# A hybrid decoder layer on eight cores: LayerNorm 2 stored from the residual buffer, four down blocks held back, the last down in two halves

## The chip, the cores and the metric

The kernel runs on the 8 cores of one Trainium2 chip, in two dies of four. Each core computes 4096 of the 4 x 8192 tokens; the cores exchange nothing. The metric is the device time in microseconds of the slowest core. A core has five engines with queues of their own: TensorE (PE), VectorE (DVE), ScalarE (ACT), GpSimd (POOL) and SyncE (SP), which only issues transfers. Transfers are also issued from ACT's and POOL's queues. An instruction whose wait is not met holds up everything behind it in its queue.

## The reference, cut to what matters

```python
p = x @ w_in     # columns: B_a | C_a | v_a | val_b | gate_b | g_a | g_b, 1024 each
y_a = (B_a * conv3(C_a * v_a)) @ w_out_a
u   = silu(layernorm(conv31(val_b * sigmoid(gate_b)) + bias)) @ w_out_b
mix = (sigmoid(g_a) * y_a + sigmoid(g_b) * u) @ w_o
x1  = layernorm(alpha * x + mix)                                  # LayerNorm 1
x2  = layernorm(alpha * x1 + relu(x1 @ w_up)**2 @ w_down)         # LayerNorm 2, the output
```

Here w_up is 1024 x 4096 and w_down 4096 x 1024. Both convolutions are causal and depthwise. Inputs and output are float32; the matmuls run in bf16.

## The kernel before, in words

Channels lie on the partitions and tokens along the free side. A core works in 8 passes of 512 tokens (T = 512, NPASS = 8, i = 0 to 7). A tile of 128 channels by 512 tokens is one step of an engine, and 1024 channels are eight of them (e_ or j = 0 to 7).

Ahead of the passes, stage F computes the gated input of the wide convolution for all tokens and puts it into DRAM (u0d). Each pass i then runs, in TensorE's order: S3 (eight chunks of four groups of eight matmuls: two gates and the two output projections, merged into M), the mix with w_o (64 matmuls; DVE adds alpha * x, ACT squares, POOL sums the squares in sumQ, DVE sums the values in sumS), S1A of the next pass (24 groups of eight), up (32 groups of eight; ACT makes relu and the square h), and down (eight blocks e_ of 32 matmuls). The wide convolution of the next pass (32 matmuls of 32 columns a tile) is put between these stages by hand. Pass 7, the last, has no S1A.

**LayerNorm over the partitions.** DVE makes bf16 sums (sbf), two matmuls with a matrix of 1/1024 (ones) spread mean and mean square over all partitions, and ln_finalize makes mu and rstd. ln_center then has two steps per tile, subtract mu and multiply by rstd, into one of three rotating buffers tt (NTT = 3). The function that it leaves behind (fin) is the ACT step with scale and shift. `take` issues tasks and keeps one or two fins back; `ln_flush` issues what is left. LayerNorm 1 has ln1_apply, the LayerNorm inside the mixer lnc_apply, LayerNorm 2 ln2_apply.

LayerNorm 2 of pass i runs in S3 of pass i+1: `take(ln2_tasks, ...)` issues two tasks at chunk 1 and one at each later chunk, on POOL. Its fin writes the result into tt[r] again and stores from there on ACT's queue, so that the next use of tt[r] waits for the store's landing. Behind the tasks on POOL stand, in passes 1 and 2, conversions of weights from float32 to a bf16 copy in DRAM (`convert`, at chunks 1 and 5). Behind the fins on ACT stand the loads of x tiles 6 and 7 for the mix (`xload`), then the mix's squares.

The residual lives in res (RES); in pass 7 the mix writes into u instead, so that the down of pass 6 may still be under way in res.

**Order around the last pass.** LATE = 3: of the eight down blocks of pass 6, blocks 0 to 4 run in pass 6, 5 to 7 after the mix of pass 7. After block 5 (late_each) stand the ones-matmuls of LayerNorm 1 and all its eight tasks, divided between DVE and POOL; their output bx feeds the up stage. The ones-matmuls of LayerNorm 2 of pass 6 follow after two groups of that up stage (up_each, f == 1), and its tasks run on POOL beside the up stage. lnc_apply for pass 7 runs beside the down of pass 6: two tasks after each block from block 1 on.

**The last down.** down_part runs eight blocks of 32 matmuls with 512 columns; block 0 is divided after 26 matmuls, so that it starts before the last h is there. ln2_last then works on all eight tiles, on DVE and POOL, in place in u, and stores on SP.

**Weights.** A block is 128 x 4096 bf16, 1 MB. `seq` lists every use of a block in order; four slots wsl (NS = 4) hold blocks, and w_next issues the load three uses ahead, on SP as soon as the use before has freed the slot (on POOL, converting, at first uses). PSUM has eight banks in rotation.

Dependencies are kept by name: an instruction waits for the last writer of what it reads, and for the readers of what it overwrites.

Of the kernel before, what the change touches and what calls it, by code (L numbers as in the profile page):

```python
# [17 lines left out]
T = 512  # L18
# [107 lines left out]
def build_nc():  # L126
# [12 lines left out]
    with ExitStack() as st:  # L139
# [46 lines left out]
        osem = [S.new_sem(f"o{i}") for i in range(NTT)]  # L186
# [5 lines left out]
        wasem = S.new_sem("wa")  # L192
        bsem = [S.new_sem(f"b{i}") for i in range(4)]

        LATE = 3
        seq = [A0 + k for k in range(6)]
        for i in range(NPASS):
            seq += [S30 + k for k in range(8)] + [WO0, WO0 + 1]
            if i < NPASS - 1:
                seq += [A0 + k for k in range(6)]  # L200
            else:
                seq += [DN0 + k for k in range(8 - LATE, 8)]
            seq += [UP0 + k for k in range(8)]
            seq += [DN0 + k for k in range(8 - LATE if i == NPASS - 2 else 8)]
        wstate = {"next_load": 0, "use": 0}
        occ = []
        seen = {}
# [181 lines left out]
        class Stats:  # L389
# [4 lines left out]
            def take(self, n, val, valid, sqv, sqid, eng="dve"):  # L394
                k = self.k
                if n == 0:
                    self.first = (val, valid, sqv, sqid)
                elif n == 1:
                    v0, i0, s0, q0 = self.first
                    tten(eng, sumQ[k][:], s0, sqv, ALU.add, reads=[q0, sqid], writes=[("sumQ", k)])  # L400
                    add(sumS[k][:], v0, val, reads=[i0, valid], writes=[("sumS", k)])
                elif n < 7:
                    tten(eng, sumQ[k][:], sumQ[k][:], sqv, ALU.add, reads=[("sumQ", k), sqid],
                         writes=[("sumQ", k)])
                    add(sumS[k][:], sumS[k][:], val, reads=[("sumS", k), valid], writes=[("sumS", k)])
# [76 lines left out]
        def ln2_apply(i, R, e_, eng="pool"):  # L482
            buf, bid = R
            r = ln_center(eng, buf[:, e_, :], (bid, e_), 1)
            def fin():
                act(tt[r][:], tt[r][:], AF.Identity, reads=[("tt", r), "cst"], writes=[("tt", r)],
                    bias=pv[:, 6, e_:e_ + 1], scale=pv[:, 5, e_:e_ + 1])
                S.dma("act", osem[r], yblk[i, :, e_, :], tt[r][:],
                      reads=[("tt", r)], writes=[("y", i, e_)])
            return fin  # L490

        def ln2_last(i, R):
            buf, bid = R
            eng = ["pool" if e_ % 3 == 2 else "dve" for e_ in range(7)] + ["pool"]

            def sub(e_):
                tten(eng[e_], buf[:, e_, :], buf[:, e_, :], mu[1][:], ALU.subtract,
                     reads=[(bid, e_), ("mu", 1)], writes=[(bid, e_)])

            order = [0, 2, 1, 5, 3, 7, 4, 6]  # L500
            for e_ in (0, 2, 1, 5, 3):
                sub(e_)
            for n, e_ in enumerate(order):
                if e_ in (7, 4, 6):
                    sub(e_)
                tten(eng[e_], buf[:, e_, :], buf[:, e_, :], rstd[1][:], ALU.mult,
                     reads=[(bid, e_), ("rstd", 1)], writes=[(bid, e_)])
                act(buf[:, e_, :], buf[:, e_, :], AF.Identity, reads=[(bid, e_), "cst"],
                    writes=[(bid, e_)], bias=pv[:, 6, e_:e_ + 1], scale=pv[:, 5, e_:e_ + 1])
                S.dma("sp", osem[n % NTT], yblk[i, :, e_, :], buf[:, e_, :],  # L510
                      reads=[(bid, e_)], writes=[("y", i, e_)])

        ln_fin = []

# [144 lines left out]
        def down_part(es, R, st_, each=None):  # L659
            rbuf, rid = R  # L660
            for e_ in es:
# [17 lines left out]
                if each is not None:  # L679
                    each(e_)  # L680

        S.dma("sp", csem[4], ident4, ident4_d, writes=["ident4"])
        S.dma("sp", csem[0], cwb, cwb_d, writes=[("sq", 1)])
        S.dma("pool", xasem, xbf[0][:, 0:4, :], xblk[2, :, 0:4, :], writes=["x0a"])
# [64 lines left out]
        for i in range(NPASS):  # L749
            last = i == NPASS - 1  # L750
            for e_ in range(6):
                xload(i, e_)

            def s3_each(j, i=i, last=last):
                if not last and j in (1, 3, 5):
                    conv(i + 1, j // 2, stC)
                if not last and i > 0:
                    if j == 0:
                        stD.finish(1)
                    else:  # L760
# [12 lines left out]
            stM = stC if last else stD  # L773
            stage_mix(i, M, R, stM)
            if not last:
                ln1_tasks = [(lambda e_=e_, R=R: ln1_apply(R, e_)) for e_ in range(8)]
                for j in range(8):
                    stage_S1A(i + 1, False, j)
                    if j == 0:
                        stM.finish(0)  # L780
                    else:
                        take(ln1_tasks, 2 if j < 3 else 1)
                    if i in (1, 2) and j == 1:
                        convert((UP0 if i == 1 else DN0 + 2) + 2)
                    if j in (2, 5):
                        conv(i + 1, 3 + j // 4, stC)
                take(ln1_tasks, 8)
                ln_flush()
            else:
                def late_each(e_, stM=stM, R=R):  # L790
                    if e_ == 8 - LATE:
                        stM.finish(0)
                        for k in range(8):
                            take([lambda k=k: ln1_apply(R, k, "pool" if k % 3 == 2 else "dve", True)], 1)
                        ln_flush()
                down_part(range(8 - LATE, 8), RES, stD, late_each)
# [12 lines left out]
            if last:  # L809
                ln_flush()  # L810
                down_part(range(8), R, stD)
                stD.finish(1)
                ln2_last(i, R)
            else:
                lnc_tasks = [(lambda j=j: lnc_apply(j)) for j in range(8)]

                def d_each(e_, i=i):
                    if e_ == 0:
                        stC.finish(0)
                    elif i < NPASS:  # L820
# [10 lines left out]
        S.final_wait("act", [(k, S.dma_cnt[k]) for k in osem])  # L831

        with nc.Block() as block:
            @block.tensor
# [92 lines left out]
```

How the kernel before makes its waits and increments, by code:

```python
    def emit(self, eng, e):  # L116
        for waits, fn, inc in self.streams[eng]:
            for k, v in waits:
                e.wait_ge(self.sems[k], v)
            if fn is None:
                continue
            ins = fn(e)
            if inc is not None:
                ins.then_inc(self.sems[inc[0]], inc[1])
```

## Time and profile before

| | us |
|---|---|
| median of 3 runs | 2259.0 (2255.71 to 2650.49) |
| the profiled execution | 2274.43 |
| its span, core 5, the slowest | 2272.9 |
| spans of the eight cores | 2234.3 to 2272.9 |
| TensorE busy in it | 2177.8 (96%) |
| DVE, ACT, POOL busy | 868.8 (38%), 902.2 (40%), 634.5 (28%) |

Times in the rows below count from the first instruction of the core. A wait is put down to the semaphore that came last. Durations of matmuls are from start to modelled end; the distance of two starts in a full stream is shorter.

### The profile page before, as it was taken

The numbers are of one execution on the slowest core, as the hardware profiler recorded it, in microseconds if no ns is written. First come the engines' busy times: TensorE is split into PE (matmuls) and PEld (weight loads), VectorE is DVE, ScalarE is ACT, GpSimd is POOL, SyncE is SP. The second block draws the span as 40 slices with busy tenths as digits, with TensorE's granted clock in tenths as the row PEclk, the third lists the DMA queues.
The fourth block names the chain that finished last, engine by engine and source line by source line (L and its number), as shares of the span: only waits on it lengthen the run. The fifth ranks groups of instructions, "written<-read, shape, count | busy, mean of one in ns | idle before, by whom it ended". The sixth has DMA issues, their size and how long they took to land.

```text
span 2272.9 us, 33255 instructions; the slowest of 8 cores (2234.3 to 2272.9 us)
## 1 busy us (share of the span) xinstructions
PE 2177.8 (96%) x11568; PEld 965.6 (42%) x11568; DVE 868.8 (38%) x1199; ACT 902.2 (40%) x1422; POOL 634.5 (28%) x538
## 2 busy tenths in 40 slices
PE   6999999999979889899999999999999999999896
PEld 3444444444434334344444444444444444444342
DVE  2121362722346023651356134803381237322604
ACT  1111231364325523354335533563346334642552
POOL 1000040514234042522343143404350426030321
PEclk9999888999989999999999999999999999999998
DMA  9997659799867997775876557655666556445352
GB/s 154 137 150 140 155 150 163 227 171 165 226 183 171 202 223 201 204 199 136 249 222 179 164 168 218 179 167 176 193 192 169 179 171 206 140 148 185 130 185 74
DMA packets 107827, 400.68 MB, mean 176 GB/s; under 512 B 13712, under 2 KB 54928, under 8 KB 68752
## 3 DMA queue, kind: packets, MB, share of 16 engines
q1 hardware_dynamic: 82656, 291.53, 42.2%
q0 software_dynamic: 14640, 88.15, 23.7%
q10 hardware_dynamic: 10368, 18.88, 2.5%
q8 instruction: 95, 1.56, 0.3%
q14 instruction: 68, 0.56, 0.1%
HBM read 432.07 MB, written 58.79 MB: 216 GB/s over the span
## 4 chain that ended last, share of the span: by engine, by line
PE 82%; DMA 9%; DVE 4%; issue 1%; POOL 1%; ACT 1%; SPq 0%; ACTq 0%; DVEq 0%; POOLq 0%
PE ps L274 78%; PE ps L426 5%; DMA wbf<-wsl 3%; DMA wsl<-wblk 2%; DMA yblk<-tt 2%; DVE sgt L297 1%; DMA h<-wblk 1%; POOL sumQ L284 1%; DMA u0d<-cvb 1%; POOL tt L284 1%; DVE cvb L284 0%; DVE tt L284 0%; DVE sumS L284 0%; DMA wsl<-wbf 0%; DVE u L284 0%
## 5 line engine op out<-in xcount | busy, mean ns | idle before, releaser
L274 PE MATMUL ps<-xbf,wsl 128*128 128x512 bf16 x2624 | 615.3, 388 | 7.0 <-DMA wsl<-wbf 3.6
L274 PE MATMUL ps<-bx,wsl 128*128 128x512 bf16 x2560 | 574.3, 382 | 19.1 <-DMA wsl<-wblk 11.9
L274 PE MATMUL ps<-h,wsl 128*128 128x512 bf16 x2496 | 544.9, 380 | 7.1 <-DMA wsl<-wblk 7.1
L280 ACT ACTIVATE tA<-ps 128x512 f32<-128x512 f32 x448 | 265.0, 594 | 462.4 <-PE ps L274 437.6
L274 PEld LDWEIGHTS ps<-xbf,wsl 128*128 128x128 bf16 x2624 | 256.3, 99 | 334.8 <-issue 71.6
L274 PEld LDWEIGHTS ps<-bx,wsl 128*128 128x128 bf16 x2560 | 249.9, 98 | 330.6 <-issue 42.0
L274 PEld LDWEIGHTS ps<-h,wsl 128*128 128x128 bf16 x2496 | 244.6, 98 | 303.5 <-issue 10.4
L284 POOL TENSOR_TENSOR tt<-tt,rstd 128x512 f32<-128x512 f32 x178 | 244.8, 1376 | 97.5 <-ACT rstd L280 74.7
L284 POOL TENSOR_TENSOR tt<-res,mu 128x512 f32<-128x512 f32 x112 | 157.6, 1407 | 384.3 <-DMA yblk<-tt 225.4
L284 POOL TENSOR_TENSOR tt<-u,mu 128x512 f32<-128x512 f32 x66 | 90.9, 1377 | 567.9 <-ACT mu L280 515.2
L274 PE MATMUL ps<-xbf,h 128*128 128x512 bf16 x1024 | 232.3, 389 | 17.2 <-DMA h<-wblk 16.9
L280 ACT ACTIVATE sq<-res 128x512 f32<-128x512 f32 x112 | 69.6, 629 | 343.1 <-DVE res L297 299.8
L284 DVE TENSOR_TENSOR tA<-ps,tA 128x512 f32<-128x512 f32 x128 | 87.8, 691 | 298.4 <-PE ps L274 255.9
L280 ACT ACTIVATE h<-tA 128x512 bf16<-128x512 f32 x256 | 161.1, 629 | 24.3 <-ACT tA L280 0.8
L274 PEld LDWEIGHTS ps<-xbf,h 128*128 128x128 bf16 x1024 | 101.1, 100 | 144.9 <-issue 43.5
L284 DVE TENSOR_TENSOR sumQ<-sumQ,sq 128x512 f32<-128x512 f32 x80 | 64.5, 807 | 243.0 <-ACT sq L280 243.0
L297 DVE SCALAR_TENSOR_TENSOR res<-res,ps 128x512 f32<-128x512 f32 x56 | 38.5, 688 | 303.1 <-PE ps L274 303.1
L297 DVE SCALAR_TENSOR_TENSOR sgt<-cvb,cwa_s,sgt 128x512 f32<-128x512 bf16 x128 | 141.3, 1104 | 14.2 <-DVE sgt L297 0.9
L426 PE MATMUL ps<-rep,cwrep 128*32 128x512 bf16 x2048 | 127.1, 392 | 4.2 <-DMA rep<-u0d 4.2
L274 PE MATMUL ps<-apre,wsl 128*128 128x512 bf16 x512 | 123.2, 384 | 0.6 <-DVE apre L284 0.6
L280 ACT ACTIVATE sgt<-ps 128x512 f32<-128x512 f32 x64 | 38.1, 597 | 185.7 <-PE ps L274 185.7
L280 ACT ACTIVATE bx<-tt,pv_s 128x512 bf16<-128x512 f32 x128 | 99.9, 804 | 20.4 <-POOL tt L284 12.6
(68 smaller groups left out, 1159.7 us busy)
## 6 DMA issues: line engine op xcount, KB each, us to landing
wsl<-wbf SPq DMA_DIRECT2D x218, 1024.0 KB, 6.2
wsl<-wblk POOLq DMA_DIRECT2D x38, 1024.0 KB, 14.8
rep<-u0d SPq DMA_DIRECT2D x256, 135.0 KB, 4.2
wbf<-wblk POOLq DMA_DIRECT2D x16, 1024.0 KB, 23.0
wbf<-wsl SPq DMA_DIRECT2D x16, 1024.0 KB, 16.6
yblk<-tt ACTq DMA_DIRECT2D x56, 256.0 KB, 6.1
xbf<-xblk POOLq DMA_DIRECT2D x13, 1024.0 KB, 15.3
xft<-xblk POOLq DMA_DIRECT2D x32, 256.0 KB, 6.7
```

The lines of the kernel that those rows point to most:

```text
L274: last = e.matmul(bank_ap, lhsT=l, rhs=r, start=(start and idx == 0), stop=(stop and idx == n - 1))
L280: S.op("act", lambda e: e.activation(out=out, in_=in_, func=func, bias=bias, scale=scale), reads=reads, writes=writes)
L284: S.op(eng, lambda e: e.tensor_tensor(out=out, in0=in0, in1=in1, op=op), reads=reads, writes=writes)
L297: S.op("dve", lambda e: e.scalar_tensor_tensor(out=out, in0=in0, scalar=scalar, in1=in1, op0=op0, op1=op1), reads=reads, writes=writes)
L426: last = e.matmul(ps[b][32 * g:32 * g + 32, :], lhsT=cwrep[:, j, g * KS + k, :], rhs=rep[r][:, g, 4 * k:4 * k + T], start=(k == 0), stop=( ...
```

## The change

Three things are changed. First, ln2_apply's ACT step writes the result into the residual buffer, and the store goes out from there. Second, LATE is 4: blocks 4 to 7 of pass 6's down run after the mix of pass 7, with LayerNorm 1 after block 4; lnc_apply of pass 7 gets three tasks per block. Third, the down of pass 7 is done in two halves of 256 tokens by a new function, down_halves: blocks 0 to 7 for the first half, then 0 to 7 for the second with the weights loaded again. LayerNorm 2 of the first half runs on POOL and ACT beside the second half's matmuls, that of the second half on DVE and ACT at the end; stores go out on SP. ln2_last is gone, and block 0 is no longer divided.

```diff
-        LATE = 3
+        LATE = 4
...
+        seq += [DN0 + k for k in range(8)]
...
         def ln2_apply(i, R, e_, eng="pool"):
             def fin():
-                act(tt[r][:], tt[r][:], AF.Identity, reads=[("tt", r), "cst"], writes=[("tt", r)],
+                act(buf[:, e_, :], tt[r][:], AF.Identity, reads=[("tt", r), "cst"], writes=[(bid, e_)],
                     bias=pv[:, 6, e_:e_ + 1], scale=pv[:, 5, e_:e_ + 1])
-                S.dma("act", osem[r], yblk[i, :, e_, :], tt[r][:],
-                      reads=[("tt", r)], writes=[("y", i, e_)])
+                S.dma("act", osem[e_], yblk[i, :, e_, :], buf[:, e_, :],
+                      reads=[(bid, e_)], writes=[("y", i, e_)])
...
+        def down_halves(i, R):
+            rbuf, rid = R
+            H = T // 2
+            col = (slice(0, H), slice(H, T))
+            m_, r_, k = mu[1], rstd[1], 1
+            def chunk(e_, hf):
+                c = col[hf]
+                uid = ("uh", e_, hf)
+                s = w_next(DN0 + e_)
+                b = nb()
+                mm(ps[b][:, 0:H], [(wsl[s][:, kc * 128:(kc + 1) * 128], h[:, kc, c]) for kc in range(32)],
+                   reads=[("wsl", s)] + [("h", kc) for kc in range(32)], writes=[("ps", b)])
+                stt(rbuf[:, e_, c], rbuf[:, e_, c], ALPHA, ps[b][:, 0:H], ALU.mult, ALU.add,
+                    reads=[(rid, e_), uid, ("ps", b)], writes=[uid])
+                rel(b)
+                q = rt("sq", 2)
+                act(sq[q][:, 0:H], rbuf[:, e_, c], AF.Square, reads=[uid], writes=[("sq", q)])
...
+            def finish(hf):
...
+            for e_ in range(8):
+                chunk(e_, 0)
+            for e_ in range(8):
+                chunk(e_, 1)
+                if e_ == 0:
+                    finish(0)
+                else:
+                    for k_ in ([0, 1] if e_ == 1 else [e_]):
+                        sub(k_, 0, "pool")
+                        scale(k_, 0, "pool")
+                        out(k_, 0)
+            finish(1)
+            for e_ in range(3):
+                sub(e_, 1, "dve")
+            for e_ in range(8):
+                scale(e_, 1, "dve")
+                if e_ + 3 < 8:
+                    sub(e_ + 3, 1, "dve")
+                out(e_, 1)
...
                 ln_flush()
-                down_part(range(8), R, stD)
-                stD.finish(1)
-                ln2_last(i, R)
+                down_halves(i, R)
...
-                        take(lnc_tasks, 2)
+                        take(lnc_tasks, 3 if i == NPASS - 2 else 2)
```

In chunk the sums follow as in Stats.take, all on DVE and 256 columns wide. finish is the two ones-matmuls and ln_finalize on one half; sub and scale are the two steps of ln_center, in place; out is the ACT step and the store of 128 KB on SP.

## Rows read from the trace of the kernel before

**Rows 1.** The cores: span, and mean granted clock as a share of 2.4 GHz.
```profile
core 5: 2272.9 us, clock 0.971
```
**Rows 2.** Waits over the whole span, cores 5 and 1: us in total, times, longest.
```profile
POOL tt L284 <- DMA yblk<-tt: 225.4, 29, 21.1
PE ps L274 <- DVE sbf L284: 20.6, 6, 11.3
...
PE ps L274 <- DVE sbf L284: 21.0, 7, 10.8
```
**Rows 3.** Timeline of TensorE in S1A of passes 1, 2, 6: start, us, [idle before].
```profile
676.39 0.59 PE L274 MATMUL ps<-sbf,ones 128*128 128x512 bf16 x1 [11.26 <-DVE sbf L284]
...
678.75 13.18 PE L274 MATMUL ps<-xbf,wsl 128*128 128x512 bf16 x48
...
947.13 12.12 PE L274 MATMUL ps<-xbf,wsl 128*128 128x512 bf16 x48
...
1902.97 10.52 PE L274 MATMUL ps<-xbf,wsl 128*128 128x512 bf16 x48
```
**Rows 4.** Stretches: us, busy PE, PEld, DVE, ACT, POOL, granted clock, DMA share, GB/s.
```profile
678.00:684.00 6.00, 5.63 (x14) 2.09 (x15) 5.46 (x10) 0.15 (x1) 1.35 (x1) 0.50 0.00 0
...
2137.80:2142.00 4.20, 4.18 (x11) 1.53 (x12) 3.27 (x7) 1.44 (x2) 0.00 (x0) 0.55 0.01 2
```
**Rows 5.** Timeline of POOL and ACT's queue at the mix of pass 1.
```profile
656.83 1.26 POOL L284 TENSOR_TENSOR tt<-res,mu 128x512 f32<-128x512 f32 x1 [21.14 <-DMA yblk<-tt]
...
665.10 1.14 ACTq L101 DMA_DIRECT2D apre<-xblk x2
```
**Rows 6.** Output stores, 600 to 680 us, then 1000 to 2090 us.
```profile
DMA to landing us min/median/max: 5.3/9.1/22.7
...
DMA to landing us min/median/max: 2.5/5.8/13.5
```
**Rows 7.** Timeline of the last down and the end, all engines.
```profile
2195.35 55.42 PE L274 MATMUL ps<-h,wsl 128*128 128x512 bf16 x256
...
2196.30 0.63 ACT L280 ACTIVATE h<-tA 128x512 bf16<-128x512 f32 x1
...
2254.95 1.35 ACT L280 ACTIVATE rstd<-rstd 128x512 f32<-128x512 f32 x2 [0.89 <-DVE rstd L297]
...
2258.79 5.09 DVE L284 TENSOR_TENSOR u<-u,rstd 128x512 f32<-128x512 f32 x3
...
2266.77 0.81 ACT L280 ACTIVATE u<-u,pv_s 128x512 f32<-128x512 f32 x1 [0.57 <-DVE u L284]
```
**Rows 8.** Timeline of TensorE, S3 and up of pass 7.
```profile
2046.83 1.89 PE L274 MATMUL ps<-bx,wsl 128*128 128x512 bf16 x8 [1.49 <-ACT bx L280]
...
2118.05 13.98 PE L274 MATMUL ps<-h,wsl 128*128 128x512 bf16 x64
2137.82 6.98 PE L274 MATMUL ps<-bx,wsl 128*128 128x512 bf16 x23 [5.79 <-ACT bx L280]
```
**Rows 9.** Timeline of POOL in pass 6's down, of DVE at the held blocks.
```profile
2030.14 1.27 POOL L284 TENSOR_TENSOR tt<-u,mu 128x512 f32<-128x512 f32 x1 [6.34 <-ACT bx L280]
...
2139.45 0.68 DVE L297 SCALAR_TENSOR_TENSOR res<-res,ps 128x512 f32<-128x512 f32 x1
...
2142.17 0.68 DVE L297 SCALAR_TENSOR_TENSOR res<-res,ps 128x512 f32<-128x512 f32 x1
...
2143.67 0.69 DVE L284 TENSOR_TENSOR sbf<-sumQ,sq 128x512 bf16<-128x512 f32 x1
```
**Rows 10.** Narrow steps: TensorE's timeline in stage F; DVE's groups by form.
```profile
189.49 0.56 PE L274 MATMUL ps<-xhbf,h 128*128 128x32 bf16 x16
...
L297 DVE SCALAR_TENSOR_TENSOR cvb<-xft,ps 128x32 bf16<-128x32 f32 x8 | 1.4, 180 | 0.0
```
**Rows 11.** Transfers 2150 to 2250 us (packets, MB, share); core 0's stretch.
```profile
q1 hardware_dynamic: 1692, 12.29, 36.0%
...
440.00:480.00 40.00, 40.00 (x233) 17.73 (x231) 7.28 (x13) 26.61 (x45) 3.76 (x7) 1.00 1.02 173
```

More of the change, by code:

```diff
@@ L185, in build_nc @@
         xfsem = [S.new_sem(f"xf{i}") for i in range(8)]
-        osem = [S.new_sem(f"o{i}") for i in range(NTT)]
+        osem = [S.new_sem(f"o{i}") for i in range(8)]
+        lsem = [S.new_sem(f"l{i}") for i in range(8)]
         csem = [S.new_sem(f"k{i}") for i in range(5)]
@@ L485, in fin @@
             def fin():
-                act(tt[r][:], tt[r][:], AF.Identity, reads=[("tt", r), "cst"], writes=[("tt", r)],
+                act(buf[:, e_, :], tt[r][:], AF.Identity, reads=[("tt", r), "cst"], writes=[(bid, e_)],
                     bias=pv[:, 6, e_:e_ + 1], scale=pv[:, 5, e_:e_ + 1])
-                S.dma("act", osem[r], yblk[i, :, e_, :], tt[r][:],
-                      reads=[("tt", r)], writes=[("y", i, e_)])
-            return fin
[L492 to L511, printed above, removed]
+                S.dma("act", osem[e_], yblk[i, :, e_, :], buf[:, e_, :],
+                      reads=[(bid, e_)], writes=[("y", i, e_)])
+            return fin
         ln_fin = []
@@ L680, in down_part, with sub, scale, out @@
                     each(e_)
+        def down_halves(i, R):
[16 more added lines that the diff above has]
+                if e_ == 0:
+                    chunk.first = q
+                elif e_ == 1:
+                    add(sumS[k][:, c], rbuf[:, 0, c], rbuf[:, 1, c], reads=[("uh", 0, hf), uid],
+                        writes=[("sumS", k)])
+                    add(sumQ[k][:, c], sq[chunk.first][:, 0:H], sq[q][:, 0:H],
+                        reads=[("sq", chunk.first), ("sq", q)], writes=[("sumQ", k)])
+                elif e_ < 7:
+                    add(sumS[k][:, c], sumS[k][:, c], rbuf[:, e_, c], reads=[("sumS", k), uid],
+                        writes=[("sumS", k)])
+                    add(sumQ[k][:, c], sumQ[k][:, c], sq[q][:, 0:H], reads=[("sumQ", k), ("sq", q)],
+                        writes=[("sumQ", k)])
+                else:
+                    add(sbf[0][:, c], sumS[k][:, c], rbuf[:, e_, c], reads=[("sumS", k), uid],
+                        writes=[("sbf", 0)])
+                    add(sbf[1][:, c], sumQ[k][:, c], sq[q][:, 0:H], reads=[("sumQ", k), ("sq", q)],
+                        writes=[("sbf", 1)])
+            def finish(hf):
+                c = col[hf]
+                bm, be = nb(), nb()
+                for r, b in ((0, bm), (1, be)):
+                    mm(ps[b][:, 0:H], [(ones[:, :], sbf[r][:, c])], reads=[("sbf", r), "ones"],
+                       writes=[("ps", b)])
+                mid, rid_ = ("mu", 1, hf), ("rstd", 1, hf)
+                act(m_[:, c], ps[bm][:, 0:H], AF.Copy, reads=[("ps", bm), ("mu", 1)], writes=[mid])
+                act(r_[:, c], ps[bm][:, 0:H], AF.Square, reads=[("ps", bm), ("rstd", 1)], writes=[rid_])
+                stt(r_[:, c], ps[be][:, 0:H], EPS, r_[:, c], ALU.add, ALU.subtract,
+                    reads=[("ps", be), rid_], writes=[rid_])
+                act(r_[:, c], r_[:, c], AF.Ln, reads=[rid_], writes=[rid_])
+                act(r_[:, c], r_[:, c], AF.Exp, reads=[rid_], writes=[rid_], scale=-0.5)
+                rel(bm, be)
+            def sub(e_, hf, eng):
+                c = col[hf]
+                tten(eng, rbuf[:, e_, c], rbuf[:, e_, c], m_[:, c], ALU.subtract,
+                     reads=[("uh", e_, hf), ("mu", 1, hf)], writes=[("uh", e_, hf)])
+            def scale(e_, hf, eng):
+                c = col[hf]
+                uid = ("uh", e_, hf)
+                tten(eng, rbuf[:, e_, c], rbuf[:, e_, c], r_[:, c], ALU.mult,
+                     reads=[uid, ("rstd", 1, hf)], writes=[uid])
+            def out(e_, hf):
+                c = col[hf]
+                uid = ("uh", e_, hf)
+                act(rbuf[:, e_, c], rbuf[:, e_, c], AF.Identity, reads=[uid, "cst"], writes=[uid],
+                    bias=pv[:, 6, e_:e_ + 1], scale=pv[:, 5, e_:e_ + 1])
+                S.dma("sp", lsem[e_], yblk[i, :, e_, c], rbuf[:, e_, c],
+                      reads=[uid], writes=[("y", i, e_, hf)])
+            for e_ in range(8):
+                chunk(e_, 0)
+            for e_ in range(8):
+                chunk(e_, 1)
+                if e_ == 0:
+                    finish(0)
+                else:
+                    for k_ in ([0, 1] if e_ == 1 else [e_]):
[10 more added lines that the diff above has]
+                out(e_, 1)
@@ L830, in build_nc @@
                 ln_flush()
-        S.final_wait("act", [(k, S.dma_cnt[k]) for k in osem])
+        S.final_wait("act", [(k, S.dma_cnt[k]) for k in osem + lsem])
         with nc.Block() as block:
```

## The prediction

> **What bounds the kernel now.** I read the busy shares first, then the cores, the waits, the timeline of TensorE, and last the timelines of the other engines where TensorE stands idle. TensorE is busy 96% of the span, so a gain can only come from the places where it waits, from its clock, or from the ends. Core 5 has the longest span and is the one profiled [rows 1]. The table of waits names two things that the change touches [rows 2]. POOL waits 225.4 us for output stores to leave the three tt buffers. TensorE waits 20.6 us for the bf16 sums (sbf) that feed a LayerNorm's ones-matmuls. The second is on TensorE's own path; the first counts only where it causes the second. A third, TensorE's waits for bx in passes 6 and 7, is seen in part 2.
>
> The timeline of TensorE tells where the 20.6 us lie [rows 3]. In passes 1 and 2 the ones-matmuls of LayerNorm 1 come late, the first by 11.26 us; in pass 6 the same place has no idle. Of the 20.6 us, 2.1 are at the very end of the kernel, so 18.5 us belong to passes 1 and 2. The wait has a second price: after it the granted clock is 0.50, its lower level of 1.2 GHz [rows 4], and the next 48 matmuls take 13.18 us in pass 1 and 12.12 us in pass 2 where a clean pass takes 10.52 [rows 3]: 2.7 + 1.6 = 4.3 us more. On core 1 the waits for sbf are 21.0 us [rows 2], so this is no oddity of core 5.
>
> Why they are late is seen on POOL and ACT in pass 1 [rows 5]. POOL's seventh LayerNorm 2 task starts only at 656.8, after 21.1 us of waiting for a store to leave tt. ACT's output step waits for POOL, and queued behind it on ACT are the two last x loads and all squares of the mix: the x loads go out at 665.1. TensorE had reached its ones-matmul at 676.39 - 11.26 = 665.1.
>
> **Part 1, stores from the residual buffer.** Per output tile the count stays one ACT activation and one 256 KB store. tt is now free when ACT has read it, so POOL's wait on stores is gone. Before, task k waited for the landing of store k-3; now it waits for ACT's step k-3, which stands ahead of it in ACT's order. Eight tasks of two 1.3 us operations fit into the eight chunks of S3, 6.9 us each, and POOL's weight conversions, which stand behind the tasks in its queue, go out earlier too. ACT's last three steps and the two x loads then follow S3's end directly. What is late next: the mix overwrites res, so its DVE step e now waits for the landing of store e. On DVE the later steps and sums queue behind it, and TensorE waits for these. S3 of pass 1 ended at about 665.1 - 5.2 - 13.8 = 646.1 (three groups and 64 matmuls at 0.216 us). Stores 5, 6 and 7 should go out between 645.5 and 648.2, the x loads by 649.2; steps 6 and 7 are ready on TensorE at 658.2 and 659.9. So a landing of up to 10.7 us costs nothing. In these 80 us stores landed in 5.3 to 22.7 us, median 9.1; in the clean passes the median is 5.8, the longest 13.5 [rows 6]. By the median nothing is lost, by the longest 12 us in pass 1. I take 3 us lost in pass 1, 2 in pass 2, and 2 of the clock's 4.3: gain 18.5 + 4.3 - 7 = 15.8 us, between 5 (landings of 20 us) and 22.8. In passes 3 to 6 I take nothing, since 5.8 is far below 10.7.
>
> **Part 2, four down blocks held back.** A down block is 55.42/8 = 6.9 us of TensorE [rows 7] and only moves, from pass 6 into the section after the last mix. There TensorE had idled 5.79 us for bx, and its next 23 matmuls took 6.81 us instead of 23 x 0.216 = 4.97 at the slower clock [rows 4, 8]: 7.6 us, all covered by one block more. Late next is the ones-matmul of LayerNorm 2 of pass 6, which comes after two up groups. All residual steps of the held blocks stand on DVE behind LayerNorm 1, whose end at 2139.45 does not move [rows 9]. Before, two steps followed, the second 2.72 us behind the first, with the last sum done at 2144.4, 2.2 us after it starts [rows 9]. Three steps bring the sums to 2139.45 + 2 x 2.72 + 2.2 = 2147.1. TensorE gets there at 2118.05 + 3 x 6.91 + 23 x 0.216 = 2143.75. So 3.4 us of idle come back, and I add 0.8 for the clock (0 to 1.6). In pass 6, S3 begins a block earlier and needs bx at 2046.83 - 1.49 - 6.9 = 2038.4 [rows 8]. There POOL had stood from 2023.8 for 6.34 us, with three of eight tasks done, until ACT emptied tt [rows 9], because only two tasks were issued per block; with three, ACT's first step moves a block earlier. Then five tasks of 2.8 us, 2.2 us of waiting behind the square of block 2, and ACT's last step of 0.8 end at 2040.8: a wait of 2.4 us where it was 1.49. Sum: 7.6 - 3.4 - 0.8 - 0.9 = 2.5 us gained, between -2 (no help from three tasks) and 7.
>
> **Part 3, the last down in halves.** It removes 256 matmuls of 512 columns and adds 512 of 256, with twice the weight loads into the array and 16 instead of 8 block transfers. A 512-column matmul takes 0.216 us [rows 7], 213.3 ns of columns at 2.4 GHz and 2.6 ns more; with the same rest a half takes 109.2 ns, and 512 of them 55.9 us against 55.3: 0.6 lost. The trace has no 256-column matmul. The nearest on the other side are the 32-column ones, each with a new 128x128 weight: 16 take 0.56 us with the end of the last, at most 35 ns each [rows 10], so loading weights does not bind. A straight line between 35 and 216 ns gives 119.5 ns, 5.9 us lost: bounds 0 and 5.9.
>
> Block 0 was split so that it could begin before the last h was squared. Undivided it waits: that square ends at 2196.93 where TensorE began at 2195.35 [rows 7], 1.65 us with the semaphore. Two more ones-matmuls cost 0.25 us.
>
> Transfers: block n+3 is asked for when block n-1 ends, so 13 blocks, 13.6 MB, must pass in 15 x 3.45 = 51.8 us, 263 GB/s. The weight queue moved 12.29 MB in 36.0% of 100 us, which is 341 GB/s while it moved; at the other end, core 0 moved 173 GB/s at full DMA share in pass 0, with conversions among it [rows 11]. At 341 nothing is lost, at 173 the passage takes 78.6 us and 27 are lost. The first row is the same transfer on the same queue, and I take 1 us. The stores of the first half stand on SP ahead of weight issues, but block 13, the first behind them, is asked for some 7.7 us ahead of its use.
> The Trainium skill speaks against this edit: DMA: Bandwidth & Descriptors (Specifications) gives a core about 358 GB/s of HBM when both cores of a pair stream. Blocks at 1.05 MB per 3.45 us and 1 MB of stores over the second half would ask for 304 + 38 = 342 GB/s, so by the page the margin is 5% and the wait about nothing, where the slow row would make it 27 us. No run here shows both cores of a pair streaming.
>
> Tail: from the last matmul at 2250.8 to the end were 22.1 us. DVE's multiplies ran 1.7 us each beside POOL [rows 7], against 0.68 for a step without POOL [rows 9], and the last ACT step ended at 2267.58 [rows 7], 16.8 us after the matmul; 5.3 us followed. Now only the second half remains, without POOL. A 256-column DVE step lies between the 0.18 us of 32 columns [rows 10] and 0.68, on the line at 0.42. The chain to rstd (5.5 us, to 2256.3 [rows 7]) shrinks to about 3.9, with the first three subtractions beside it to 4.2; then 13 steps on DVE, 5.5, and 0.6 for ACT: 10.3 us, plus 5.1: 15.4. Gain 6.7 us, between 3 and 9.5. The first half's LayerNorm lies on POOL and ACT under the second half's 28 us of matmuls.
> Sum of part 3: 6.7 - 0.6 - 1.65 - 0.25 - 1 = 3.2 us, between -28 and 7.
>
> **Sum.** 15.8 + 2.5 + 3.2 = 21.5 us of the profiled execution's 2274.4, so 2252.9. That execution is 15 us above the median of 2259.0, and another core waited as long for the same [rows 2]. For the core that sets a median run I take 21, and predict 2238 us.
>
> **Rivals.** (a) The wait moves: stores of passes 1 and 2 land as late as 20 us, DVE's residual steps wait for them, and part 1 gives 5 us, not 15. For it speak the 21 us waits [rows 2, 5]; against it that stores and conversions go out earlier, at a less crowded time. 2259 - 5 - 6 = 2248.
> (b) The other side: the last down becomes bound by its transfers, at the 173 GB/s of pass 0, and loses 27 us instead of 1. 2259 - 21 + 26 = 2264. It decides below about 185 GB/s, where 13.6 MB take 22 us over the 51.8. For it: all cores reload blocks at about the same time. Against: the queue's 341 GB/s.
> (c) All three parts at their good ends: stores in time, clock kept, tail 9 us shorter, about 31 us: 2228.
> (d) The change does not do what it says: conversions crowd the weight loads just as much once POOL is earlier, TensorE waits for wsl instead, and part 1 gives nothing. Then 2259 - 6 = 2253.
>
> **How the numbers follow.** Forecast 0.48, (a) 0.22, (b) 0.09, (c) 0.13, (d) 0.08. The forecast's own range is 2230 to 2247. The range that leaves out about 2 in 10 is 2224 to 2259. 2% of this kernel is 45 us, about what a measurement can tell from no change. Faster by that would need more than every good end together: 0.04. Slower by it needs (b) at a rate well below its row's: 0.02. Within: 0.94.
>
> **What would show it.** Right: no POOL wait on yblk; in passes 1 and 2 TensorE's idle before the ones-matmuls of LayerNorm 1 under 4 us each; an idle of about 3.4 us before the ones-matmul after the second up group of pass 7, and none before that up stage; 256-column matmuls at 109 ns; the end 15 to 16 us after the last matmul of down. Wrong: DVE's res steps in the mix waiting for yblk<-res (a); TensorE waiting for wsl in the last down, with weight landings above 10 us (b); waits for wsl in passes 1 and 2 grown by what sbf lost (d).

## The result, and the profile after

The changed kernel took **2238.1 us** (median of 6 runs, 2233.0 to 2240.5). Its ratio to the kernel before is **0.9905, 95% interval [0.9893, 0.9918]**, 21 us less, which is well inside 2%. (Runs in which the cores of one die showed a lower granted clock are left out of every ratio and of the times below; beside this one they were three of six of the kernel before, and the other three took 2255.7 to 2259.0.) The time and the sum of the prediction were met. Its three terms were not: the first was too large, the second did not exist, the third was too small.

The profiled execution took 2234.9 us, with core 1 the slowest at 2233.3 us. Lines have moved by two: matmuls are L276, ACT steps L282, two-operand steps on DVE and POOL L286, the residual steps L299.

Waits of core 1 over the whole span (us in total, times, longest):

```profile
POOL tt L286 <- ACT res L282: 168.2, 36, 12.1
...
PE ps L276 <- DVE sbf L286: 8.9, 6, 2.9
...
DVE res L299 <- DMA apre<-xblk: 7.6, 2, 4.7
```

POOL's wait for stores [rows 2] is gone; POOL now waits for ACT's step on the tile in res, up to 12.1 us at a time, and no core has a row of TensorE waiting for POOL. TensorE's wait for sbf on this core fell from 21.0 us [rows 2] to 8.9, and 4.8 of those lie in pass 7 and at the end, seen below. The third line is DVE's residual steps waiting for the x tiles that use apre as a buffer. In the kernel before this wait was longer on this core:

```profile
DVE res L297 <- DMA apre<-xblk: 20.7, 4, 13.7
```

On no core of the changed kernel does a row show DVE waiting for `yblk<-res`.

TensorE in S1A of passes 1 and 2 on core 1 (start, us, [idle before]):

```profile
649.67 0.38 PE L276 MATMUL ps<-sbf,ones 128*128 128x512 bf16 x1 [2.37 <-DVE sbf L286]
650.27 0.58 PE L276 MATMUL ps<-sbf,ones 128*128 128x512 bf16 x1 [0.23 <-DVE cvb L304]
650.65 12.05 PE L276 MATMUL ps<-xbf,wsl 128*128 128x512 bf16 x48
...
911.14 0.38 PE L276 MATMUL ps<-sbf,ones 128*128 128x512 bf16 x1 [1.68 <-DVE sbf L286]
911.75 0.38 PE L276 MATMUL ps<-sbf,ones 128*128 128x512 bf16 x1 [0.23 <-DVE cvb L304]
911.96 10.52 PE L276 MATMUL ps<-xbf,wsl 128*128 128x512 bf16 x48
```

On this core the idle in pass 1, 10.77 us before, is 2.37 us now; that in pass 2, 2.89 and 2.88 us ahead of the two ones-matmuls before, is 1.68 us. After the shorter one the 48 matmuls take the 10.52 us of a clean pass; after the longer one 12.05, so part of the clock's loss stays. The longest such idle on any core is 4.50 us, on core 7 in pass 2.

The same core in pass 7:

```profile
2010.55 1.89 PE L276 MATMUL ps<-bx,wsl 128*128 128x512 bf16 x8 [3.03 <-ACT bx L282]
...
2102.49 5.13 PE L276 MATMUL ps<-bx,wsl 128*128 128x512 bf16 x23
2110.53 0.38 PE L276 MATMUL ps<-sbf,ones 128*128 128x512 bf16 x1 [2.92 <-DVE sbf L286]
2111.31 0.59 PE L276 MATMUL ps<-sbf,ones 128*128 128x512 bf16 x1 [0.40 <-DVE sbf L286]
2111.69 51.91 PE L276 MATMUL ps<-bx,wsl 128*128 128x512 bf16 x233
2165.16 31.60 PE L276 MATMUL ps<-h,wsl 128*128 128x256 bf16 x288 [1.56 <-ACT h L282]
2196.59 0.38 PE L276 MATMUL ps<-sbf,ones 128*128 128x256 bf16 x2
2196.81 24.62 PE L276 MATMUL ps<-h,wsl 128*128 128x256 bf16 x224
```

The 5.79 us before the up stage [rows 8] are gone (the second line has no wait). In their place stand 3.03 us for bx in S3, where 1.49 were, and 2.92 + 0.40 us for the sums. From 2165.16 to 2196.59, 288 matmuls of 256 columns start 109.1 ns apart, and none waits for a weight block.

The end, DVE and ACT of core 1, and the weight loads during the last down (xcount, KB each, median us to landing):

```profile
2224.10 1.09 DVE L286 TENSOR_TENSOR u<-u,mu 128x256 f32<-128x256 f32 x3
...
2228.66 1.09 DVE L286 TENSOR_TENSOR u<-u,rstd 128x256 f32<-128x256 f32 x3
2228.78 2.07 ACT L282 ACTIVATE u<-u,pv_s 128x256 f32<-128x256 f32 x4 [0.35 <-DVE u L286]
```

```profile
wsl<-wbf SPq DMA_DIRECT2D x13, 1024.0 KB, 6.6
```

The last down matmul ends at 2221.43, the last ACT step at 2230.85, the span at 2233.3: a tail of 11.9 us where 22.1 were. Three narrow DVE steps take 1.09 us in a row, about 0.335 us from one start to the next, where the multiplies of before took 1.7 us each [rows 7].

One engine more takes part in the end. Each engine closes its program with an instruction DRAIN, and the program ends when all have done so. POOL's DRAIN, in the kernel before on core 5 and in the changed one on core 1 (ns min/median/max, start in us):

```profile
L833 POOLq DRAIN  x1: 10862/10862/10862, 2261.8 to 2261.8; - x1
```
```profile
L902 POOLq DRAIN  x1: 10269/10269/10269, 2211.6 to 2211.6; - x1
```

In both it ends 9.3 us after POOL's last step. Before, POOL's last step ended 9.5 us before the end of the span, so that on all eight cores its DRAIN ended last, 0.23 us before the end; ACT, which waits for the last store to land, had been through 2.8 us earlier. In the changed kernel POOL's last step ends 20 to 21 us before the end and its DRAIN 11 to 12 us before, and ACT's wait for the last store ends last.

### The profile page after: what moved, and what is told of

Read it like the earlier page. It is cut to its first block, busy times and chain, and to the rows that moved or that the text cites. A ratio compares the mean times of both kernels' runs of the same rounds, so it can differ in the third digit from the quotient of the medians.

```text
span 2233.3 us, 33915 instructions; the slowest of 8 cores (2212.2 to 2233.3 us)
## 1 busy us (share of the span) xinstructions
PE 2152.4 (96%) x11826; PEld 984.9 (44%) x11826; DVE 858.4 (38%) x1228; ACT 908.4 (41%) x1442; POOL 644.4 (29%) x548
## 3 DMA queue, kind: packets, MB, share of 16 engines
q0 software_dynamic: 14640, 88.15, 23.8%
## 4 chain that ended last, share of the span: by engine, by line
PE 79%; DMA 12%; DVE 5%; issue 2%; ACT 1%; POOL 1%; SPq 0%; ACTq 0%; DVEq 0%; POOLq 0%
PE ps L276 74%; DMA wbf<-wsl 6%; PE ps L428 4%; DVE sgt L299 2%; DMA wsl<-wbf 2%; DMA apre<-xblk 1%; DMA wsl<-wblk 1%; DMA h<-wblk 1%; DMA u0d<-cvb 1%; DVE sumS L286 1%; POOL tt L286 0%; DVE cvb L286 0%; SPq L109 0%; DVE tt L286 0%; DVE cvb L304 0%
## 5 line engine op out<-in xcount | busy, mean ns | idle before, releaser
L276 PE MATMUL ps<-xbf,wsl 128*128 128x512 bf16 x2624 | 601.1, 382 | 14.2 <-DMA wsl<-wbf 8.1
L276 PE MATMUL ps<-bx,wsl 128*128 128x512 bf16 x2560 | 571.4, 381 | 12.3 <-DMA wsl<-wblk 9.3
L276 PE MATMUL ps<-h,wsl 128*128 128x512 bf16 (+1 forms) x2752 | 546.6, 360 | 11.2 <-DMA wsl<-wblk 6.2
L282 ACT ACTIVATE tA<-ps 128x512 f32<-128x512 f32 x448 | 264.9, 594 | 451.4 <-PE ps L276 421.7
L276 PEld LDWEIGHTS ps<-xbf,wsl 128*128 128x128 bf16 x2624 | 253.4, 98 | 332.6 <-issue 40.2
L276 PEld LDWEIGHTS ps<-h,wsl 128*128 128x128 bf16 x2752 | 269.6, 98 | 284.7 <-issue 17.1
L276 PEld LDWEIGHTS ps<-bx,wsl 128*128 128x128 bf16 x2560 | 249.4, 98 | 321.2 <-issue 26.7
L286 POOL TENSOR_TENSOR tt<-tt,rstd 128x512 f32<-128x512 f32 x178 | 246.9, 1387 | 95.6 <-ACT rstd L282 72.6
L286 POOL TENSOR_TENSOR tt<-res,mu 128x512 f32<-128x512 f32 x112 | 162.5, 1451 | 326.1 <-ACT res L282 168.2
L286 POOL TENSOR_TENSOR tt<-u,mu 128x512 f32<-128x512 f32 x66 | 91.9, 1392 | 545.9 <-ACT mu L282 500.3
L276 PE MATMUL ps<-xbf,h 128*128 128x512 bf16 x1024 | 225.8, 382 | 16.8 <-DMA h<-wblk 16.8
L282 ACT ACTIVATE sq<-res 128x512 f32<-128x512 f32 x112 | 70.1, 630 | 357.3 <-DVE res L299 321.8
L286 DVE TENSOR_TENSOR tA<-ps,tA 128x512 f32<-128x512 f32 x128 | 88.0, 691 | 302.6 <-PE ps L276 264.7
L282 ACT ACTIVATE h<-tA 128x512 bf16<-128x512 f32 x256 | 161.1, 629 | 24.3 <-ACT tA L282 0.7
L276 PEld LDWEIGHTS ps<-xbf,h 128*128 128x128 bf16 x1024 | 99.7, 98 | 139.2 <-issue 23.1
L286 DVE TENSOR_TENSOR sumQ<-sumQ,sq 128x512 f32<-128x512 f32 (+1 forms) x85 | 65.3, 768 | 238.5 <-ACT sq L282 237.2
L299 DVE SCALAR_TENSOR_TENSOR res<-res,ps 128x512 f32<-128x512 f32 x56 | 38.5, 688 | 299.2 <-PE ps L276 299.2
L299 DVE SCALAR_TENSOR_TENSOR sgt<-cvb,cwa_s,sgt 128x512 f32<-128x512 bf16 x128 | 141.4, 1105 | 14.2 <-DVE sgt L299 0.9
L276 PE MATMUL ps<-apre,wsl 128*128 128x512 bf16 x512 | 123.4, 385 | 4.1 <-DVE apre L286 4.1
L428 PE MATMUL ps<-rep,cwrep 128*32 128x512 bf16 x2048 | 122.3, 380 | 3.1 <-DMA rep<-u0d 3.1
L282 ACT ACTIVATE bx<-tt,pv_s 128x512 bf16<-128x512 f32 x128 | 100.3, 805 | 28.9 <-POOL tt L286 21.2
L282 ACT ACTIVATE sgt<-ps 128x512 f32<-128x512 f32 x64 | 38.1, 597 | 179.2 <-PE ps L276 179.2
## 6 DMA issues: line engine op xcount, KB each, us to landing
xbf<-xblk POOLq DMA_DIRECT2D x13, 1024.0 KB, 15.8
```

What stands on the lines that cost most here:

```text
L276: last = e.matmul(bank_ap, lhsT=l, rhs=r, start=(start and idx == 0), stop=(stop and idx == n - 1))
L299: S.op("dve", lambda e: e.scalar_tensor_tensor(out=out, in0=in0, scalar=scalar, in1=in1, op0=op0, op1=op1), reads=reads, writes=writes)
L428: last = e.matmul(ps[b][32 * g:32 * g + 32, :], lhsT=cwrep[:, j, g * KS + k, :], rhs=rep[r][:, g, 4 * k:4 * k + T], start=(k == 0), stop=( ...
```

## The experiments

Two measures are used below. "Section" is the stretch from the start of the last tile of the wide convolution (in pass 6) to the end of the span, which holds parts 2 and 3; the kernel before has 281.4 to 282.6 us there over its eight cores, mean 281.9, the changed one 272.9 to 275.3, mean 274.25. "Idle" is TensorE's idle time in passes 1 and 2 (380 to 1130 us), where a wait ended it, mean of the cores: 36.1 us before (14.8 of it for sbf), 27.7 after (2.6 for sbf). Ratios are to the kernel before; each took 4 to 13 runs.

**Each part alone, and the whole without the first.** The first has only ln2_apply's hunk of the change (and the semaphores for its stores), the second LATE = 4 and the three tasks per block, the third down_halves in place of ln2_last; the fourth is the changed kernel with ln2_apply as before.

> The kernel before with part 1 alone (LayerNorm 2 stored from the residual buffer). Theory A (POOL's wait on stores is what made the sums of passes 1 and 2 late): the waits of TensorE for sbf in passes 1 and 2 fall from 10 to 18 us a core to under 6 together, the time falls by 12 to 16 us (0.5 to 0.7%). Theory B (the waits only change their name: transfers are the bound there, and the gain of the whole change is mostly the shorter end): TensorE's waits for wsl in passes 1 and 2 grow by most of what sbf loses, and the time falls by 5 us or less.

> The kernel before with part 2 alone (four blocks held back, three lnc tasks per block). Both theories: the 5.8 us before the up stage of pass 7 are gone, about 3 us come back before the ones-matmuls behind its second group, the wait for bx in S3 of pass 7 grows from 1.5 to 3 us; the time falls by 1 to 4 us, near what can be measured. Nothing changes before pass 6.

> The kernel before with part 3 alone (last down in two halves). Theory A: the end is 10 us shorter, the two halves cost 2.5 us more on TensorE (last h, ones-matmuls, matmuls of 256 columns), the time falls by 6 to 9 us. Theory B asks for more than half of the whole change's gain here: 11 us or more.

> The changed kernel with part 1 undone (LayerNorm 2 written to tt and stored from there; parts 2 and 3 stay). Theory A: slower than the changed kernel by 12 to 16 us, so 0.2 to 0.5% faster than before; the waits for sbf of passes 1 and 2 are back at 10 to 18 us a core. Theory B: slower than the changed kernel by 5 us or less, 0.6 to 0.8% faster than before. If the parts add up, this run equals the sum of the runs with part 2 alone and part 3 alone within 4 us.

| kernel | us | ratio, 95% | section | idle (sbf) |
|---|---|---|---|---|
| stores alone | 2244.8 | 0.9949 [0.9935, 0.9964] | 282.1 | 26.7 (2.0) |
| LATE alone | 2257.6 | 1.0009 [0.9994, 1.0025] | 281.9 | 34.1 (13.4) |
| halves alone | 2247.1 | 0.9973 [0.9960, 0.9987] | 274.2 | 34.1 (14.4) |
| whole without stores | 2248.3 | 0.9957 [0.9926, 0.9989] | 273.7 | 33.0 (13.2) |

The stores are worth 11.5 us [8, 15], a little under the 12 to 16 of theory A, and the whole without them is 11.7 us slower than the whole. LATE gives nothing, where 1 to 4 us were expected. The halves give 6.1 us [3, 9] by the time and 7.7 by the section. With the section's measure of the halves the parts add up to 11.5 + 0 + 7.7 = 19.2 beside the whole's 21.4 [18.5, 24]; by the times alone they add up to 11.5 - 2.0 + 6.1 = 15.6, each uncertain by some 3 us.

**How does the store wait reach TensorE?** The prediction had seen two roads in its rows of pass 1: POOL late, so ACT late, so the x loads late; and the conversions behind POOL's tasks. Two runs turn them. In the first, the changed kernel keeps its stores in res, but the conversions move to later chunks:

```diff
-                if i in (1, 2) and j in (1, 5):
-                    convert((UP0 if i == 1 else DN0 + 2) + j // 5)
+                if i in (1, 2) and j in (3, 7):
+                    convert((UP0 if i == 1 else DN0 + 2) + j // 7)
```

> The changed kernel, with the four weight conversions of passes 1 and 2 that stand behind chunks 1 and 5 of the S3 stage put behind chunks 3 and 7. The theory (the waits of TensorE on sbf in passes 1 and 2 came from GpSimd waiting for y stores, and nothing else) expects these waits to stay low, 1 to 6 us per core as in the changed kernel, and the time within 3 us of it (2235 to 2242 us where before is 2257). The rival (what helped is that the conversions are through earlier, because GpSimd is no longer held up ahead of them) expects the sbf waits, or waits for a converted slice (wsl from wbf), to grow by 8 us or more per core, and the time by 8 to 12 us, back to the 2249 us of the run without the stores.

2245.2 us, ratio 0.9942 [0.9926, 0.9959], idle 35.9 us (15.4 for sbf): no store holds POOL, and yet the whole idle of before is back. The theory fails and the rival is met: the sbf waits are 12.8 us per core above the changed kernel's, where it asked for 8 or more, and the time is 8 us above, where it asked for 8 to 12. On core 1, passes 1 and 2:

```profile
PE ps L276 <- DVE sbf L286: 15.5, 2, 8.2
DVE res L299 <- DMA yblk<-res: 15.1, 4, 5.5
...
DVE res L299 <- DMA apre<-xblk: 10.1, 2, 5.5
```

The waits have gone where rival (a) had put them, to DVE's residual steps, which wait for the landing of stores and of x. The issues of x tiles 6 and 7 between 595 and 665 us on core 1 show why (KB each, median us to landing), in the kernel before, the changed one, this one, and the changed one with its x loads first (further down):

```profile
apre<-xblk ACTq DMA_DIRECT2D x2, 256.0 KB, 5.9
```
```profile
apre<-xblk ACTq DMA_DIRECT2D x2, 256.0 KB, 15.8
```
```profile
apre<-xblk ACTq DMA_DIRECT2D x2, 256.0 KB, 24.4
```
```profile
apre<-xblk ACTq DMA_DIRECT2D x2, 256.0 KB, 10.9
```

Before, these loads went out at 646.06 on core 1 and were quick. The changed kernel issues them at 629.08, 17 us earlier, while three weight blocks and three output stores, the stores just ahead of them on ACT's own queue, are still under way, and DVE has them at 645.25 instead of 652.09: 7 us earlier. Its conversion had left at 603.15 and landed at 622.45. Here the conversion leaves at 617.47, straight ahead of the stores and loads, and lands at 637.78, and the loads take 24.4 us. How much of a load's time is due to the queue's own stores and how much to the other queues no run separates. The Trainium skill, DMA: Bandwidth & Descriptors (Queues, rings and completion order), says that a DMA engine serves the queues that have work for it in turn, a packet each; by that a load's time goes by what else is under way, and the trace agrees: 5.9 to 24.4 us for one and the same 256 KB.

The second run is the kernel before, stores still from tt, with the x loads ahead of ACT's last two steps:

```diff
                     if j == 7:
+                        for e_ in (6, 7):
+                            xload(i, e_)
                         ln_flush()
...
-            for e_ in (6, 7):
-                xload(i, e_)
+            if last or i == 0:
+                for e_ in (6, 7):
+                    xload(i, e_)
```

> The kernel before with one edit: the loads of x tiles 6 and 7 issued on ScalarE's queue ahead of its last two LayerNorm steps instead of behind them, in passes 1 to 6; the y stores still leave from tt. In the kernel before, on core 1 in pass 1, GpSimd waits 21.99 us for a store, ScalarE behind it issues the x loads at 646.06, VectorE waits 13.72 us for them, and GpSimd's six sums of squares start only at 649.00. Theory one (the store wait reaches TensorE through the late x loads alone): the sbf waits of passes 1 and 2 fall from a mean of 14.8 us per core to 4 or less, and the time by 8 to 12 us, as with part 1. Theory two (it reaches TensorE through GpSimd's own queue as well, whose six sums of 1.47 us start late): the sbf waits fall by a third at most, to 10 us or more, and the time by 5 us at most.

2253.2 us, ratio 0.9990 [0.9968, 1.0012]; sbf 10.7 us per core. That is what theory two expected. Passes 1 and 2 of core 1:

```profile
PE ps L274 <- DVE sbf L284: 12.4, 4, 7.5
...
DVE sbf L284 <- POOL sumQ L284: 9.9, 2, 7.2
...
DVE res L297 <- DMA apre<-xblk: 5.1, 3, 2.5
```

DVE's longest wait for x on this core, 13.72 us before, is 2.5 us now, and the sums wait for POOL instead, whose six additions stand behind the held-up tasks. So the store wait reaches TensorE by ACT with its x loads and by POOL's own sums: closing the first gives little while the second is open. The conversions' place in time is a third road. The run with later conversions shows that this road alone can bring the idle back in the changed kernel; that it was at work in the kernel before is argued, not shown: there the conversion left 15.6 us ahead of DVE's first residual step of pass 1 on core 1, in the changed kernel 26.9, in the run with later conversions 9.1.

**Is more to be had in passes 1 and 2?** The same reordering in the changed kernel:

> The changed kernel, with the loads of x tiles 6 and 7 issued on ScalarE's queue before the three flushed LayerNorm steps instead of behind them, in passes 1 to 6. The changed kernel's trace has VectorE waiting 2.0 to 7.6 us at a time for these loads where before it waited for nothing there. If these late loads hold up the column sums of passes 1 and 2, VectorE's waits for x fall below 1 us, the sbf waits fall from a mean of 2.6 us per core to about 1, and the time falls by 1 to 3 us. If the transfers are late because the queues are full in these passes (weights in 4-byte form), the issue order changes nothing: the same waits, the time within 2 us of the changed kernel.

2230.8 us, ratio 0.9882 [0.9864, 0.9899], sbf 0.85 us per core, idle 23.8 us. That is 5 us less than the changed kernel, uncertain by 5, where 1 to 3 were expected. The expectation was wrong in one point, DVE's wait for x in the kernel before, which was 4.0 to 19.7 us a core in passes 1 and 2. On all cores this wait is gone now, and DVE waits 1.0 to 4.8 us a core for the landing of stores (`yblk<-res`) instead: what rival (a) named, in small. The wait for converted weight blocks stayed (6.2 us per core before the edit, 6.7 after).

**What became of part 2?** The changed kernel with the sums after the fourth up group instead of the second (first hunk), and, in another run, with two of pass 7's eight lnc tasks (tiles 4 and 7) on DVE (second hunk):

```diff
-                if last and f == 1:
+                if last and f == 3:
                     stD.finish(1)
...
-                lnc_tasks = [(lambda j=j: lnc_apply(j)) for j in range(8)]
+                lnc_tasks = [(lambda j=j, i=i: lnc_apply(j, "dve" if i == NPASS - 2 and j in (4, 7) else "pool"))
+                             for j in range(8)]
```

> The changed kernel with one line changed: the statistics of LayerNorm 2 of pass 6 finished behind the fourth group of the last up stage instead of the second. The sums then have 3.45 us more (16 matmuls of 216 ns) before TensorE needs them. The theory expects the waits of 2.92 and 0.40 us gone or below 0.5 us together, the clock of the up stage held, and 3 to 5 us less than the changed kernel. The rival, that the ones-matmul waits for something that moves with it (VectorE or ScalarE work queued behind the up groups), expects a wait of 2 us or more at the new place and no change of the time.

> The changed kernel with one edit: two of the eight LayerNorm steps ahead of the up stage of pass 7 (tiles 4 and 7) on VectorE instead of GpSimd. The changed kernel waits 3.03 us for bx there on every core, and five of its eight cores then reach the sums' wait 1.6 us later than the other three, with a granted clock of 0.62 to 0.65 in the first 3.6 us behind the wait. If the clock falls because of this wait, then with the wait at 0.5 us all eight cores reach the sums' wait at one and the same distance from the last convolution (147.5 to 148 us), and the last section is 2.5 us shorter on three cores and 4.2 us shorter on five; the time falls by 2.5 to 4.2 us. If the split of the cores comes from elsewhere, two groups 1.6 us apart stay, and the time falls by 2.5 us at most.

The later sums: 2231.0 us, ratio 0.9881 [0.9865, 0.9897], section 270.4 (3.9 shorter, as expected). The two tasks on DVE: 2228.2 us, ratio 0.9866 [0.9850, 0.9882], section 269.2 (5.1 shorter, where 2.5 to 4.2 were expected; by the ratio 8.8 us, uncertain by 5). Both waits lie on the path, and what they cost with their clock is won back when they are taken away. With later sums, core 1:

```profile
2106.89 0.38 PE L276 MATMUL ps<-sbf,ones 128*128 128x512 bf16 x1 [0.94 <-DVE sbf L286]
2107.67 0.38 PE L276 MATMUL ps<-sbf,ones 128*128 128x512 bf16 x1 [0.40 <-DVE sbf L286]
2107.88 48.51 PE L276 MATMUL ps<-bx,wsl 128*128 128x512 bf16 x224
```

1.98 of the 3.32 us of waiting are gone, not the nearly all of it that was expected, and 1.9 of the section's 3.9 us are left for the clock: the 224 matmuls take 216.6 ns each with the end of the last, so there is no slow start. With two tasks on DVE the wait for bx is 0.46 to 0.48 us, and the split of the cores into two groups is gone, as its first theory expected: all eight come out of the first wait for the sums 147.5 us after the start of the last convolution tile, where it was 150.4 on three and 152.0 on five. The section is shorter than expected in the main because on four cores the slow start behind the sums is gone too (last section). The windows behind the bx wait of the changed kernel show the split itself, core 0 and then core 1 (us, busy PE, granted clock, DMA share, GB/s):

```profile
1995.80:1999.40 3.60, 3.60 (x12) 0.65 0.89 204
1999.40:2003.40 4.00, 4.00 (x18) 0.89 0.98 343
```
```profile
2010.60:2014.20 3.60, 3.60 (x17) 1.00 0.83 265
```

The five slow cores have a clock of 0.53 to 0.65 in these first 3.6 us. The same wait of 3.0 us costs core 0 another 0.35 x 3.6 + 0.11 x 4 = 1.7 us, and core 1 nothing.

**All mends together.** Sums later, tasks on DVE, x loads first, and block 0 of the first half divided after 24 matmuls:

```diff
+                n = 24 if e_ == 0 and hf == 0 else 32
+                mm(ps[b][:, 0:H], prs[:n], reads=[("wsl", s)] + [("h", kc) for kc in range(n)],
+                   writes=[("ps", b)], start=True, stop=n == 32)
+                if n < 32:
+                    mm(ps[b][:, 0:H], prs[n:], reads=[("wsl", s)] + [("h", kc) for kc in range(n, 32)],
+                       writes=[("ps", b)], start=False, stop=True)
```

> The changed kernel with four mends: the statistics of LayerNorm 2 of pass 6 finished behind the fourth group of the last up stage instead of the second; the first block of the last down in two pieces of 24 and 8 matmuls, so that it can start before the last tile of h; the x loads ahead of the flushed steps; two of the eight LayerNorm steps ahead of the up stage of pass 7 on VectorE instead of GpSimd. The theory, that part 2 of the change gave nothing because 3.3 us of waiting for the sums (and about 1.5 us of lower clock behind it) and 3.0 us of waiting for bx ate what it saved, expects these two waits gone or below 1 us each, the wait for the last h (1.56 us) gone, and in all 6 to 9 us less than the changed kernel, 2227 to 2232 us where before is 2257. The rival, that waits only change place (the next late thing is h or VectorE's own queue), expects less than 3 us.

**2223.0 us, ratio 0.9845 [0.9829, 0.9861]**, 13.5 us less than the changed kernel, uncertain by 5, and more than the 6 to 9 expected. The section is 264.9 us, 9.4 shorter. Of the other 4 us, 2.0 are seen as shorter idle in passes 1 and 2 (25.7 us); the rest is within the uncertainty. Core 0 of it:

```profile
2000.02 1.89 PE L276 MATMUL ps<-bx,wsl 128*128 128x512 bf16 x8 [0.47 <-ACT bx L282]
...
2099.71 0.38 PE L276 MATMUL ps<-sbf,ones 128*128 128x512 bf16 x1 [0.68 <-DVE sbf L286]
...
2149.05 31.60 PE L276 MATMUL ps<-h,wsl 128*128 128x256 bf16 x288
```

It is the fastest of all the kernels here.

## Where the prediction was right, and which of its steps failed

**The time** came out right by luck: each of the three terms was mis-sized, and errors of both signs met. Part 1 was set at 15.8 us and gave about 11.5, part 2 at 2.5 and gave none, part 3 at 3.2 and gave 7.7 in its section. The steps that failed are, in part 1, the base of 18.5 us and the landing of the x loads, put at nothing; in part 2, the 0.8 us for the clock; in part 3, the 5.1 us behind the last ACT step.

**Part 1, right in its cause, wrong in its size.** POOL's wait fell away and the idles before the ones-matmuls shrank below 4 us, as forecast, but for one of 4.50 us on core 7. Two steps failed. The base of 18.5 us was core 5's, the largest of the eight cores; their mean is 14.8, and 12.2 of that went. And the 5 us lost were put on the landing of stores, which no core of the changed kernel waits for: on core 1 in pass 1 seven of the eight landed in 11.0 to 16.0 us, above the 10.7 that the prediction called free, but DVE's last two steps were held by x by then. The prediction had the x loads out some 9 us ahead of their use and did not price their landing; they took 15.8. Beside that, TensorE's other waits, most of them for DVE, grew by 3.4 us per core, from 1.0 to 4.4 (2.3 of it behind a tile of the wide convolution in S1A, where before had none), and those for weight blocks by 0.35. The former are 3.7 us with the x loads first, and their cause was not isolated. So the mean idle fell by 8.4 us; on the four cores with most of it from 37.9 to 44.9 down to 27.7 to 32.7, some 10 us, near the 11.5 that the stores alone gave. Rivals (a) and (d) did not occur, but (a) was close by: conversions two chunks later bring it about in full.

**Part 2, wrong in the term for the clock.** The waits themselves were met: 3.32 us for the sums against 3.4 forecast, none before the up stage, 3.03 for bx against 2.4. But the clock was charged with 0.8 us where both waits cost 1.7: the sums' on all eight cores (53.9 us from the second ones-matmul to the first matmul of the last down, where core 0 of the run with two tasks on DVE, with no slow start, has 52.2), the bx wait on five. So 7.6 - 3.3 - 1.5 - 1.7, less 1.7 on five cores, is 1.1 or -0.6: nothing. LATE alone shows just this split: its section is 280.7 to 280.8 us on three cores and 282.5 on five, where the kernel before has 281.9 in the mean. Two runs showed both prices by taking the waits away.

**Part 3, right in its mechanism, wrong in the size of the tail.** 109.1 ns a matmul against 109.2, 1.56 us for the last h against 1.65. The transfers cost next to nothing (1.0 forecast). The tail shrank by 10.2 us, not 6.7, which was even beyond the upper bound of 9.5: the last ACT step came 9.4 us after the last matmul (10.3 forecast), and only 2.45 us followed it instead of the 5.1 that had been carried over from before (the prediction's own rows gave 5.3). The step that failed is this constant. It is not the size of the last store: its landing took 2.04 us with 256 KB on core 5 before and 1.82 us with 128 KB on core 1 after. Of the 5.3 us, 2.8 were POOL's DRAIN, shown with the profile after, which ended that much later than ACT's wait for the last store. The change moves POOL's work away from the end, and the 2.8 us go with it. It is the same in every kernel here: on all cores of the four that keep ln2_last, ACT is through 3.0 to 3.1 us before the end and POOL's DRAIN ends 0.23 us before it; on all cores of the eight with down_halves, ACT's wait ends last. With 10.2 - 0.6 - 1.56 - 0.25 the sum is 7.8, beside the section's 7.7.

**Rival (b)** fell clearly: 13 blocks landed in 5.0 to 8.4 us, and the only wait for one was 0.17 us, on core 0.

## What to carry to other kernels

A wait that is removed frees everything queued behind it, so follow each of the freed items, transfers above all, to the traffic that it now meets: an earlier issue is not an earlier landing. Price a new wait of some 3 us on TensorE with what the clock takes after it, and ask whether it can be moved behind a few more matmuls or its work divided over two engines; here two waits that the change brought were worth as much as the gain that they had swallowed. Take a waiting time from all cores, not from the one that is profiled. And look at what ends last on every engine, the closing instructions included: here a few steps on GpSimd near the end held up the end of the program behind work that had already been stored.

## What the runs showed of the hardware that was not expected

The clock after a short idle is not a fixed price. In these profiles 1.68 us of idle left it at 1.00; 2.37 us cost 1.5 us over the next 48 matmuls; 2.92 + 0.40 us cost 1.7 on all eight cores of the changed kernel, but nothing on three cores of the whole without stores; and 3.03 us, the same on all eight cores to 0.02 us, cost 1.7 on five and nothing on three. In the run with two tasks on DVE, 2.62 us and up to 0.40 more cost four cores nothing (the 233 matmuls of core 0 took 50.45 us) and the other four 1.1 to 1.7. What sets this apart is not settled by these runs.

Eight cores that each reload 1 MB blocks every 3.5 us (15.16 MB of transfers in the 52 us from 2165 on core 1, 292 GB/s) showed no wait above 0.17 us in the last down.

GpSimd's closing DRAIN lasts 10.3 to 10.9 us and ends 9.3 us after its last step, on all cores of all twelve kernels; where GpSimd works until shortly before the end, this sets the end.
